# Samples' part of a depthwise convolution: taps on two engines, or one GpSimd product and one VectorE sum

## The chip, the cores and the metric

The kernel runs on one core of one Trainium2 chip. The metric is the device time of one execution in microseconds, as the median of the runs shown. The engines are TensorE (PE), VectorE (DVE), ScalarE (ACT), GpSimd (POOL) and SyncE (SP); each works through its own list of instructions in order, and they wait for each other on semaphores.

## What is computed

Two layers of a decoder trunk run on 512 prompt positions and on 8 samples of 8 positions each (576 positions in all). The change lies in layer 0, whose mixer is a convolution module over 768 channels:

```python
def conv_module(z, buf, dw, dw_b, ln_g, ln_b):
    u = z[..., :CONV_CH] * jax.nn.sigmoid(z[..., CONV_CH:])
    u_full = jnp.concatenate([buf.astype(u.dtype), u], axis=1)
    y = lax.conv_general_dilated(u_full, dw[:, None, :].astype(u.dtype), (1,), 'VALID',
                                 dimension_numbers=('NWC', 'WIO', 'NWC'),
                                 feature_group_count=CONV_CH) + dw_b.astype(u.dtype)
    y = jax.nn.silu(layernorm(y, ln_g, ln_b))
    return y, u_full[:, -(CONV_WIDTH - 1):]
```

The convolution is causal and depthwise with 31 taps: each output position is the sum of 31 products of a tap's weight with the input at 31 consecutive positions, plus a bias for the channel. The prompt starts from 30 zeros, each sample from 30 rows of its cache. All is in float32.

## The kernel before, in words

Channels lie on the 128 partitions, positions in the free dimension, so the 768 channels are six tiles of 128. For each tile c, TensorE multiplies the normalised activations with two chunks of the input weights (`product`, L1461): one for the value, one for the gate. Every chunk of weights is loaded by SP, split into a high and a low part by ScalarE (`hi`, L1063) and VectorE (`lo`, L400, called the split below), and used in three products. ScalarE takes the sigmoid (L1242), and VectorE the GLU (L674 to L677): its result goes to `uP` (30 + 512 positions) for the prompt and `uS` (8 samples of 30 + 8 positions).

The taps are shared out. TensorE takes the first 8 taps of a tile (16 of tiles 4 and 5) as products with diagonal matrices: for each tap one matmul over 512 prompt positions (L1651) and one over 64 sample positions (L1652). The diagonals come from GpSimd (`diagonals`, L2106, one select of 8 x 128 elements, two for tiles 4 and 5), which may write those of tile c only when TensorE is through the taps of tile c - 2. ScalarE adds the bias and moves both parts to `yc` (`y_begin`, L1235 and L1236). VectorE adds the other 23 (or 15) taps (`taps`, L698 for the prompt, L701 for the samples), each as multiply and add on `yc`. Every such instruction waits for the one that wrote the same part before:

```python
if j > begin:
    dve.wait_ge(vchain, steps.value() - 1)
```

The order on each engine is written out by hand. On TensorE it is products of tile c, taps of tile c - 1, and after tile 5's taps the two chunks for the cross-attention's queries (from 205.64 us). On VectorE it is `conv_tile(c)`: GLU of c, a split, the first 11 taps of tile c - 2, a split, its other 12 taps. Tiles 2 to 5 run in a hardware loop of two passes, so taps of tiles 0 to 3 lie in the loop. The taps of tiles 4 and 5 follow outside a loop, in pieces of 3, 12, 5, 5 and 5, between splits of the memory weights and the norms of the query heads (L429, L430). GpSimd works in order too: the diagonals of the six tiles, then the stores of the convolution states and the loads of the memory caches.

Of the kernel before, what the change touches and what calls it, by code (L numbers as in the profile page):

```python
# [21 lines left out]
ALU = mybir.AluOpType  # L22
ACT = mybir.ActivationFunctionType
# [3 lines left out]
AX_X = mybir.AxisListType.X  # L27

P = 128
# [26 lines left out]
def build(nc, x_prompt, x_sample, cache_conv, cache_fox_k, cache_fox_v, cache_fox_logf,  # L56
# [5 lines left out]
    SEQ, D = x_prompt.shape[1:]  # L62
    NB, NQ = x_sample.shape[:2]
    NS = NB * NQ
    T = SEQ + NS
# [3 lines left out]
    W = conv_dw.shape[1]  # L69
    H = W - 1  # L70
    CH = conv_dw.shape[2]
    KC = CH // P
# [8 lines left out]
    NM = mem_prompt.shape[1]  # L81
# [11 lines left out]
    PE_TAPS = 8  # L93
# [66 lines left out]
    with ExitStack() as ctx:  # L160
        def sem(name):
            return ctx.enter_context(nc.semaphore(name))
# [3 lines left out]
        def at(name, shape, offset, dt=F32):  # L166

            size = 4
            for n in shape[1:]:
                size *= n  # L170
            end = offset + size + (-size) % 32
            assert end <= nc.sbuf_usable_end, (name, end)
            return nc.alloc_sbuf_tensor_at(name, shape, dt, offset=offset), end
# [21 lines left out]
        V_DWB, V_LNG, V_LNB = 6 * KD, 6 * KD + KC, 6 * KD + 2 * KC  # L195
        V_MQ = 6 * KD + 3 * KC
        N_VEC = V_MQ + 4
        vec = sb("vec", [P, N_VEC])
        dw_at = top[0]
        dw = sb("dw", [P, KC, W])  # L200
# [9 lines left out]
        def memory_buffers(n, o, far, rows_at):  # L210

            b = {}
            start = o
            for name, shape in (("prob", [P, 2, 2, 512 if n else NM]), ("pT", [P, 2, 4, P]), ("km", [P, MT, MW]),
                                ("vm", [P, MT, MW]), ("kmT", [P, MP, NM]), ("qm", [P, MP, T]),
                                ("qd", [P, GS, MP, QR]), ("o", [P, MW])):
                b[name], o = at(f"{name}{n}", shape, o)
                if name == "vm":  # L220
                    parts_end = o
            end = o
            if n:
                b["mem"], rows_end = at(f"mem{n}", [P, MT, D], rows_at)
                b["stage"], _ = at(f"stage{n}", [P, 2, 2 * NM], rows_end)
                b["mH"], o = at(f"mH{n}", [P, KD, NM], start, F32R)
                b["mL"], o = at(f"mL{n}", [P, KD, NM], o, F32R)
                assert o <= parts_end
                o = far
            else:  # L230
                b["mem"], o = at(f"mem{n}", [P, MT, D], o)
                b["stage"] = tmp[:, :, 0:2 * NM]
                b["mH"], o = at(f"mH{n}", [P, KD, NM], o, F32R)
                b["mL"], o = at(f"mL{n}", [P, KD, NM], o, F32R)
            b["ks"], o = at(f"ks{n}", [P, GS, MT, MW], o)
            b["vs"], o = at(f"vs{n}", [P, GS, MT, MW], o)
            b["ksT"], o = at(f"ksT{n}", [P, GS, MP, NM], o)
            return b, end, o


        uP, o = at("uP", [P, KC, H + SEQ], BASE)
        uS, o = at("uS", [P, KC, NB, H + NQ], o)
        yc_at = o
        yc, o = at("yc", [P, KC, T], o)
        mb0, _, o0 = memory_buffers(0, o, None, None)
        ks_at = o0 - 3 * 4 * GS * MT * MW
        stP, o = at("stP", [H, CH], ks_at)
        stS, o = at("stS", [GS * H, GR, CH], o)
        usc, o = at("usc", [P, KC, NB, H], o)
        diag, o = at("diag", [P, 2, PE_TAPS, P], o)  # L250
# [3 lines left out]
        xin, o = at("xin", [P, TT + 1, D], yc_at)  # L254
        vrow, o = at("vrow", [N_VEC, P], o)
        dwrow, o = at("dwrow", [W, CH], o)
        crow, o = at("crow", [GS * H, GR, CH], o)

        gH, o = at("gH", [P, KF, T], BASE, F32R)
        gL, o = at("gL", [P, KF, T], o, F32R)  # L260

        qkT, o = at("qkT", [P, 2 * HP, T], BASE)
        vtok, o = at("vtok", [P, TT + 1, CH], o)
        lf, o = at("lf", [P, TT + 1, NH], o)
        ctok, o = at("ctok", [P, TT + 1, NH], o)
        work, o = at("work", [P, 4, (TT + 1) * NH], o)
        maskd, o = at("maskd", [P, P], o)
# [74 lines left out]
        consts1 = sem("consts1")  # L342
        vchain = sem("vchain")
        diag_ready, taps_ready, y_begun = sem("diag_ready"), sem("taps_ready"), sem("y_begun")
        ysq_used, swish_done, usc_done = sem("ysq_used"), sem("swish_done"), sem("usc_done")

        x_new, sq_done, sq_used, ss_ready = (sem(n) for n in ("x_new", "sq_done", "sq_used", "ss_ready"))
# [39 lines left out]
        def _(dve):  # L387
# [294 lines left out]
            def taps(c0, i, first, end):  # L682


                c = bass.ds(c0 + 2 * i, 1)
                y = yc[:, c, :].rearrange("p o n -> p (o n)")
                begin = 2 * PE_TAPS if c0 >= KC - 2 else PE_TAPS
                if first == begin:
                    link(nc.vector.tensor_copy(dw2[:, c0 % 2, :], dw[:, c, :].rearrange("p o w -> p (o w)")))  # L689
                    dve.wait_ge(y_begun, c0 + 1 + 2 * i)  # L690
                for j in range(first, end):
                    w = dw2[:, c0 % 2, j:j + 1]
                    uj = uP[:, c, j:j + SEQ].rearrange("p o n -> p (o n)")
                    sj = uS[:, c, :, j:j + NQ].rearrange("p o b n -> p (o b) n")
                    yp, ysm = y[:, 0:SEQ], y[:, SEQ:T].rearrange("p (b n) -> p b n", b=NB)
                    if j > begin:
                        dve.wait_ge(vchain, steps.value() - 1)
                    steps.inc(nc.vector.scalar_tensor_tensor(out=yp, in0=uj, scalar=w, in1=yp, op0=ALU.mult, op1=ALU.add))  # L698
                    if j > begin:
                        dve.wait_ge(vchain, steps.value() - 1)  # L700
                    last = nc.vector.scalar_tensor_tensor(out=ysm, in0=sj, scalar=w, in1=ysm, op0=ALU.mult, op1=ALU.add)  # L701
                    if j < W - 1:
                        steps.inc(last)
                    else:
                        last.then_inc(y_done, 1)
# [14 lines left out]
            for c in range(2):  # L720
                conv_tile(c)
            with dve.Fori(0, KC // 2 - 1) as i:
                steps.enter(i, 4 * (W - PE_TAPS))
                for c in range(2, 4):
                    conv_tile(c, i)
            steps.leave(KC // 2 - 1)
# [328 lines left out]
        def _(act):  # L1055
# [173 lines left out]
            def y_begin(c0, i=0):  # L1229

                c = c0 + 2 * i
                act.wait_ge(taps_ready, c0 + 1 + 2 * i)
                bias = vec[:, bass.ds(V_DWB + c0 + 2 * i, 1)]
                y = yc[:, bass.ds(c, 1), :].rearrange("p o n -> p (o n)")
                nc.scalar.activation(y[:, 0:SEQ], ps[:, 4 * (c0 % 2), 0:SEQ], ACT.Identity, bias=bias)  # L1235
                nc.scalar.activation(y[:, SEQ:T], ps[:, 4 * (c0 % 2) + 1, 0:NS], ACT.Identity, bias=bias).then_inc(y_begun, 1)  # L1236

            def gate(c0, i=0):
                act.wait_ge(w_used, 2 * c0 + 2 + 4 * i)
# [189 lines left out]
        def _(pe):  # L1429
# [211 lines left out]
            def taps(c0, i=0):  # L1641

                pe.wait_ge(u_done, c0 + 1 + 2 * i)
                pe.wait_ge(diag_ready, c0 + 1 + 2 * i)
                c = bass.ds(c0 + 2 * i, 1)
                n = 2 * PE_TAPS if c0 >= KC - 2 else PE_TAPS
                for j in range(n):
                    uj = uP[:, c, j:j + SEQ].rearrange("p o n -> p (o n)")
                    sj = uS[:, c, :, j:j + NQ].rearrange("p o b n -> p (o b) n")
                    w = (diag, diag2)[j // PE_TAPS][:, c0 % 2, j % PE_TAPS]  # L1650
                    nc.tensor.matmul(ps[:, 4 * (c0 % 2), 0:SEQ], w, uj, start=(j == 0), stop=(j == n - 1))  # L1651
                    mm = nc.tensor.matmul(ps[:, 4 * (c0 % 2) + 1, 0:NS].rearrange("p (b n) -> p b n", b=NB), w, sj,  # L1652
                                          start=(j == 0), stop=(j == n - 1))
                mm.then_inc(taps_ready, 1)
            conv_tile(0, ready=(a_ready, 0))
            pe.wait_ge(tr_free, tr[0])
# [400 lines left out]
        def _(pool):  # L2057
# [44 lines left out]
            def diagonals(c):  # L2102
                if c >= 2:
                    pool.wait_ge(taps_ready, c - 1)
                for n in range(2 if c >= KC - 2 else 1):
                    last = nc.gpsimd.affine_select(  # L2106
                        out=(diag, diag2)[n][:, c % 2],
                        in_=dw[:, c, n * PE_TAPS:(n + 1) * PE_TAPS].unsqueeze(2).broadcast_to([P, PE_TAPS, P]),
                        compare_op=ALU.is_equal, fill=0.0, base=0, pattern=[[0, PE_TAPS], [-1, P]], channel_multiplier=1)
                last.then_inc(diag_ready, 1)  # L2110
            memory(0)
            pool.wait_ge(tr_free, marks["start"])
            for c in range(KC):
                diagonals(c)
            pool.wait_ge(tr_free, marks["conv states"])
            store(new_conv_p[0, 0], stP[:])
            for G in range(GR):
# [125 lines left out]
```

## Time and profile before

| | us |
|---|---|
| median of 3 runs | 2062.54 (2060.16 to 2063.29) |
| the profiled execution | 2061.77 |
| its span, first to last instruction | 2060.1 |
| TensorE busy in the span | 1828.9 |
| VectorE busy | 964.4 |
| ScalarE busy | 541.7 |
| GpSimd busy | 125.8 |

The convolution lies between about 60 and 270 us of the span. Busy shares of the whole span are averages over stages with different limits, so this stretch is read by itself.

### The profile page before, as it was taken

How to read it: one execution, taken by the hardware profiler on the slowest of the kernel's cores; microseconds unless marked ns; L12 is line 12 of the kernel's file. 1: busy time of each engine (PE TensorE's matmuls, PEld its weight loads, DVE VectorE, ACT ScalarE, POOL GpSimd, SP SyncE). 2: the span in 40 equal slices, each digit the busy share in tenths (PEclk: the TensorE clock that was granted, in tenths of full speed). 3: DMA queues.
4: the chain of work that ended last, by engine and by line, in shares of the span. 5: the costliest groups of instructions: out<-in, count | busy, mean ns of one | idle time of the engine just before them, and what ended most of it. 6: DMA issues, size and time to landing. Idle time of an engine off the chain costs nothing.

```text
span 2060.1 us, 36026 instructions
## 1 busy us (share of the span) xinstructions
PE 1828.9 (89%) x13959; PEld 1588.1 (77%) x13959; DVE 964.4 (47%) x1532; ACT 541.7 (26%) x901; POOL 125.8 (6%) x267
## 2 busy tenths in 40 slices
PE   5999565899999999799877898988979899999998
PEld 4876434889999999799754555555549799999997
DVE  5397875443333222477554655566533533333222
ACT  3211223232222211243321333333322322222110
POOL 1000000000000000244210000000000000000000
PEclk9999866999999999999986999999989999999999
DMA  3211121222222322223352577777862122223221
GB/s 116 62 42 31 31 88 47 76 62 82 83 84 84 94 85 76 67 67 79 99 173 65 161 246 245 246 246 256 266 220 82 57 83 84 83 82 93 75 84 60
DMA packets 239464, 224.68 MB, mean 109 GB/s; under 512 B 12114, under 2 KB 199588, under 8 KB 239354
## 3 DMA queue, kind: packets, MB, share of 16 engines
q1 hardware_dynamic: 229168, 200.83, 31.9%
q0 software_dynamic: 8768, 19.09, 2.9%
q10 hardware_dynamic: 1418, 3.29, 0.5%
q8 instruction: 69, 1.13, 0.2%
q14 instruction: 41, 0.34, 0.1%
HBM read 215.37 MB, written 7.80 MB: 108 GB/s over the span
## 4 chain that ended last, share of the span: by engine, by line
PE 77%; DVE 14%; ACT 4%; issue 2%; DMA 1%; ACTq 0%; SPq 0%; DVEq 0%; POOL 0%
PE ps L1461 55%; PE ps L1816 4%; PE ps L1651 3%; PE ps L1832 2%; PE ps L1863 2%; PE ps L1443 1%; DVE tmp L419 1%; PE ps L1837 1%; DVE yc L698 1%; PE ps L1907 1%; DVE aL L423 1%; DVE prob L921 1%; DVE rb L429 1%; DVE rb L414 1%; PE ps L1923 1%
## 5 line engine op out<-in xcount | busy, mean ns | idle before, releaser
L1461 PE MATMUL ps<-aH,wH 128*128 128x288 f32 x2224 | 488.1, 301 | 50.0 <-DVE aL L423 34.5
L1461 PE MATMUL ps<-aL,wH 128*128 128x288 f32 x2224 | 480.9, 298 | 0.0
L1461 PE MATMUL ps<-aH,wL 128*128 128x288 f32 x2224 | 480.8, 298 | 0.0
L1461 PEld LDWEIGHTS ps<-aH,wH 128*128 128x128 f32 x2224 | 362.7, 191 | 59.3 <-issue 35.6
L400 DVE TENSOR_TENSOR wL<-raw,wH 128x1024 fp32r<-128x1024 f32 (+1 forms) x179 | 232.0, 1296 | 339.2 <-ACT wH L1063 336.1
L1461 PEld LDWEIGHTS ps<-aH,wL 128*128 128x128 f32 x2224 | 363.0, 191 | 0.0
L1461 PEld LDWEIGHTS ps<-aL,wH 128*128 128x128 f32 x2224 | 363.0, 191 | 0.0
L1063 ACT ACTIVATE wH<-raw 128x1024 fp32r<-128x1024 f32 (+1 forms) x179 | 199.0, 1112 | 409.2 <-PE ps L1461 359.6
L1461 PE MATMUL ps<-gH,wH 128*128 128x288 f32 x704 | 151.9, 297 | 4.8 <-DVE gL L616 4.8
L1461 PE MATMUL ps<-gH,wL 128*128 128x288 f32 x704 | 151.6, 296 | 0.0
L1461 PE MATMUL ps<-gL,wH 128*128 128x288 f32 x704 | 151.6, 296 | 0.0
L1816 PE MATMUL ps<-ident,kring 128*128 128x128 f32 x768 | 117.7, 292 | 21.8 <-ACT kT L1339 10.7
L1816 PEld LDWEIGHTS ps<-ident,kring 128*128 128x128 f32 x768 | 86.3, 146 | 61.4 <-issue 33.4
L612 DVE TENSOR_TENSOR tmp<-ps,sq 128x576 f32<-128x576 f32 x44 | 33.3, 758 | 181.7 <-PE ps L1461 181.7
L1461 PEld LDWEIGHTS ps<-gH,wH 128*128 128x128 f32 x704 | 113.4, 189 | 5.3 <-DVE gL L616 5.3
L1461 PEld LDWEIGHTS ps<-gH,wL 128*128 128x128 f32 x704 | 113.4, 189 | 0.0
L1461 PEld LDWEIGHTS ps<-gL,wH 128*128 128x128 f32 x704 | 113.3, 189 | 0.0
L1185 ACT ACTIVATE gH<-tmp 128x576 f32 (+1 forms) x44 | 30.2, 686 | 249.8 <-DVE tmp L612 249.8
L698 DVE SCALAR_TENSOR_TENSOR yc<-uP,dw,yc (+1 forms) x122 | 92.8, 761 | 1.7 <-DVE dw L689 1.2
L588 DVE TENSOR_TENSOR xT<-xT,ps 128x576 f32<-128x576 f32 (+1 forms) x32 | 24.2, 755 | 147.3 <-PE ps L1461 147.3
L899 DVE COPY kT<-ps 128x512 f32<-128x512 f32 x96 | 66.1, 688 | 52.2 <-PE ps L1816 50.0
L1339 ACT ACTIVATE kT<-ps 128x512 f32<-128x512 f32 x96 | 56.9, 593 | 120.3 <-PE ps L1816 120.2
(302 smaller groups left out, 1916.4 us busy)
## 6 DMA issues: line engine op xcount, KB each, us to landing
kring<-in_cache_fox_k_dram SPq DMA_DIRECT2D x128, 384.0 KB, 3.8
vring<-in_cache_fox_v_dram SPq DMA_DIRECT2D x128, 384.0 KB, 4.0
raw<-in_w_gate_up_dram SPq DMA_DIRECT2D x88, 512.0 KB, 3.7
raw<-in_w_down_dram SPq DMA_DIRECT2D x32, 704.0 KB, 4.5
raw<-in_fox_w_in_dram SPq DMA_DIRECT2D x21, 512.0 KB, 3.9
raw<-in_w_out_dram SPq DMA_DIRECT2D x16, 512.0 KB, 3.7
raw<-in_conv_w_in_dram SPq DMA_DIRECT2D x14, 512.0 KB, 3.8
raw<-in_w_mem_kv_dram SPq DMA_DIRECT2D x8, 512.0 KB, 3.6
```

The lines of the kernel that those rows point to most:

```text
L400: nc.vector.tensor_tensor(wL[s][:, 0:size], raw[:, s, 0:size], wH[s][:, 0:size].bitcast(F32), ALU.subtract).then_inc(lo_done, 1)
L612: nc.vector.tensor_tensor(halves(tmp[:, f0 % 2]), acc(2 * (f0 % 2) + 1), halves(sq[:, f0 % 2]), ALU.mult).then_inc(g_done, 1)
L698: steps.inc(nc.vector.scalar_tensor_tensor(out=yp, in0=uj, scalar=w, in1=yp, op0=ALU.mult, op1=ALU.add))
L899: nc.vector.tensor_copy(kT[:, n % 2, 2 * g:2 * g + 2, :].rearrange("p a n -> p (a n)"), ps[:, 5, :]).then_inc(yg_v, 1)
L1063: nc.scalar.activation(wH[s][:, 0:size], raw[:, s, 0:size], ACT.Copy).then_inc(hi_done, 1)
L1185: nc.scalar.activation(gH[:, f, :].rearrange("p o n -> p (o n)"), tmp[:, f0 % 2], ACT.Copy).then_inc(gH_done, 1)
L1339: nc.scalar.activation(kT[:, n % 2, 2 * g:2 * g + 2, :].rearrange("p a n -> p (a n)"), ps[:, 4, :], ACT.Copy).then_inc(yg_a, 1)
L1461: mm = nc.tensor.matmul(ps[:, 2 * slot + h, 0:HT], weights[:, w], a[:, k0 + k, h * HT:(h + 1) * HT], start=(first and k == 0 and weights i ...
L1651: nc.tensor.matmul(ps[:, 4 * (c0 % 2), 0:SEQ], w, uj, start=(j == 0), stop=(j == n - 1))
L1816: mm = nc.tensor.transpose(ps[:, 4 + G % 2, x * P:(x + 1) * P], kring[n % RING][:, pp, hp * P:(hp + 1) * P], ident[:])
L1832: nc.tensor.matmul(ps[QR * j:QR * j + QR, bank, 0:KEYS], qx[:, q, 2 * j + odd, :], kT[:, K_, 2 * j + odd, :], start=(odd == 0), stop=False ...
L1863: mm = nc.tensor.matmul(ps[QR * j:QR * j + QR, 3, 0:4 * DH], pTs[:, k, QR * j:QR * j + QR], vring[m % RING][:, pp, 4 * DH * j:4 * DH * (j ...
```

## The change

The samples' part leaves TensorE, ScalarE's start and VectorE's taps. GpSimd multiplies, for each channel tile, all 31 windows of all 64 sample positions with the 31 weights in one instruction (64 x 31 products), copies the bias beside them as a 32nd element, and VectorE sums each row of 32 in one reduction, which stands just ahead of the last prompt tap. The product buffer `uw` is single and lies where the attention's weights come later, so the product of tile c waits for the sum of tile c - 1. In GpSimd's list the diagonals of tile c + 1 stand ahead of the product of tile c. VectorE's prompt taps now wait for the prompt tap just before them, with no sample tap in between.

```diff
+        uw, _ = at("uw", [P, NB, NQ, W + 1], o)
...
-                    sj = uS[:, c, :, j:j + NQ].rearrange("p o b n -> p (o b) n")
-                    yp, ysm = y[:, 0:SEQ], y[:, SEQ:T].rearrange("p (b n) -> p b n", b=NB)
+                    yp = y[:, 0:SEQ]
+                    if j == W - 1:
+                        dve.wait_ge(uw_done, c0 + 1 + 2 * i)
+                        nc.vector.tensor_reduce(y[:, SEQ:T], uw[:].rearrange("p b q w -> p (b q) w"), AX_X, ALU.add).then_inc(uw_used, 1)
                     if j > begin:
-                        dve.wait_ge(vchain, steps.value() - 1)
-                    steps.inc(nc.vector.scalar_tensor_tensor(out=yp, in0=uj, scalar=w, in1=yp, op0=ALU.mult, op1=ALU.add))
-                    if j > begin:
-                        dve.wait_ge(vchain, steps.value() - 1)
-                    last = nc.vector.scalar_tensor_tensor(out=ysm, in0=sj, scalar=w, in1=ysm, op0=ALU.mult, op1=ALU.add)
+                        dve.wait_ge(vchain, steps.value())
+                    last = nc.vector.scalar_tensor_tensor(out=yp, in0=uj, scalar=w, in1=yp, op0=ALU.mult, op1=ALU.add)
...
-                nc.scalar.activation(y[:, 0:SEQ], ps[:, 4 * (c0 % 2), 0:SEQ], ACT.Identity, bias=bias)
-                nc.scalar.activation(y[:, SEQ:T], ps[:, 4 * (c0 % 2) + 1, 0:NS], ACT.Identity, bias=bias).then_inc(y_begun, 1)
+                nc.scalar.activation(y[:, 0:SEQ], ps[:, 4 * (c0 % 2), 0:SEQ], ACT.Identity, bias=bias).then_inc(y_begun, 1)
...
-                    nc.tensor.matmul(ps[:, 4 * (c0 % 2), 0:SEQ], w, uj, start=(j == 0), stop=(j == n - 1))
-                    mm = nc.tensor.matmul(ps[:, 4 * (c0 % 2) + 1, 0:NS].rearrange("p (b n) -> p b n", b=NB), w, sj,
-                                          start=(j == 0), stop=(j == n - 1))
+                    mm = nc.tensor.matmul(ps[:, 4 * (c0 % 2), 0:SEQ], w, uj, start=(j == 0), stop=(j == n - 1))
...
+            def sample_windows(c):
+                pool.wait_ge(u_done, c + 1)
+                if c:
+                    pool.wait_ge(uw_used, c)
+                x = uS[:, c, :, 0:NQ]
+                windows = bass.AP(tensor=x.tensor, offset=x.offset, ap=[list(x.ap[0]), list(x.ap[1]), [1, NQ], [1, W]])
+                nc.gpsimd.tensor_tensor(uw[:, :, :, 0:W], windows, dw[:, c, :].unsqueeze(1).unsqueeze(1).broadcast_to([P, NB, NQ, W]),
+                                        ALU.mult)
+                bias = vec[:, V_DWB + c:V_DWB + c + 1].unsqueeze(2).broadcast_to([P, NB, NQ])
+                last = nc.gpsimd.tensor_copy(uw[:, :, :, W:W + 1].rearrange("p b q o -> p b (q o)"), bias)
+                last.then_inc(uw_done, 1)
+            diagonals(0)
             for c in range(KC):
-                diagonals(c)
+                if c + 1 < KC:
+                    diagonals(c + 1)
+                sample_windows(c)
```

## Rows read from the trace of the kernel before

**Rows 1.** Stages by windows: length, busy time by engine, granted clock, DMA.

```profile
111.77:157.05 45.28, 43.31 (x257) 35.35 (x257) 41.44 (x86) 7.10 (x10) 3.64 (x4) 1.00 0.13 36
```

**Rows 2.** Chain that ended last: start us, us, what.

```profile
60.11 19.45 PE ps L1461 x144
...
187.35 0.91 PE ps L1651 x2
...
205.64 6.67 PE ps L1461 x48
```

**Rows 3.** Timeline of VectorE: start us, us, instruction [idle before].

```profile
133.97 1.07 DVE L689 COPY dw<-dw 128x31 f32 x1
135.30 1.29 DVE L698 SCALAR_TENSOR_TENSOR yc<-uP,dw,yc  x1 [0.26 <-DVE dw L689]
...
156.40 1.11 DVE L701 SCALAR_TENSOR_TENSOR yc<-uS,dw,yc  x1
157.43 1.59 DVE L698 SCALAR_TENSOR_TENSOR yc<-uP,dw,yc  x1
...
183.60 0.45 DVE L674 TENSOR_TENSOR uP<-ps,sq 128x288 f32 x1
...
184.27 0.21 DVE L677 TENSOR_TENSOR uS<-ps,sq 128x64 f32 x1
...
213.49 1.23 DVE L400 TENSOR_TENSOR wL<-raw,wH 128x1024 fp32r<-128x1024 f32 x1 [17.40 <-ACT wH L1063]
```

**Rows 4.** Timeline of TensorE in tile 0's taps; two records make one matmul.

```profile
80.43 1.08 PE L1651 MATMUL ps<-uP,diag 128*128 128x512 f32 x2
81.34 0.34 PE L1652 MATMUL ps<-uS,diag 128*128 128x64 f32 x2
81.51 1.07 PE L1651 MATMUL ps<-uP,diag 128*128 128x512 f32 x2
```

**Rows 5.** Timeline of ScalarE behind those taps.

```profile
88.79 0.31 ACT L1236 ACTIVATE yc<-ps,vec 128x64 f32<-128x64 f32 x1
```

**Rows 6.** Timeline of VectorE: splits, and taps in the loop.

```profile
68.51 1.23 DVE L400 TENSOR_TENSOR wL<-raw,wH 128x1024 fp32r<-128x1024 f32 x1
...
106.66 0.75 DVE L698 SCALAR_TENSOR_TENSOR yc<-uP,dw,yc  x1
107.33 0.28 DVE L701 SCALAR_TENSOR_TENSOR yc<-uS,dw,yc  x1
107.56 0.75 DVE L698 SCALAR_TENSOR_TENSOR yc<-uP,dw,yc  x1
...
119.63 1.23 DVE L400 TENSOR_TENSOR wL<-raw,wH 128x1024 fp32r<-128x1024 f32 x1 [3.16 <-ACT wH L1063]
```

**Rows 7.** Timeline of VectorE in layer 1's loop over query and key heads.

```profile
933.37 0.82 DVE L430 SCALAR_TENSOR_TENSOR qkT<-tmp,vec,rb 128x576 f32 x1 [0.15 <-DVE rb L429]
```

**Rows 8.** Timeline of VectorE behind the loop.

```profile
226.40 0.74 DVE L698 SCALAR_TENSOR_TENSOR yc<-uP,dw,yc 128x512 f32<-128x512 f32 x1
...
227.26 0.74 DVE L698 SCALAR_TENSOR_TENSOR yc<-uP,dw,yc 128x512 f32<-128x512 f32 x1
...
228.12 3.74 DVE L429 RECIPROCAL rb<-rb 128x576 f32<-128x576 f32 x1
231.90 0.82 DVE L430 SCALAR_TENSOR_TENSOR qm<-tmp,vec,rb 128x576 f32<-128x576 f32 x1
```

**Rows 9.** Groups of VectorE by line and form: busy us, mean ns, idle before.

```profile
L967 DVE TENSOR_REDUCE stat<-S 96x1 f32<-96x2112 f32 x8 | 18.7, 2342 | 0.0
```

**Rows 10.** Timeline of GpSimd: one select, and both selects of tile 5.

```profile
88.24 1.09 POOL L2106 TENSOR_SCALAR_AFFINE_SELECT diag<-dw 128x1024 f32<-128x1024 f32 x1 [43.60 <-PE ps L1652]
...
156.14 2.34 POOL L2106 TENSOR_SCALAR_AFFINE_SELECT diag<-dw 128x1024 f32<-128x1024 f32 x2 [20.09 <-PE ps L1652]
```

**Rows 11.** Groups of GpSimd by line and form: busy us, mean ns, idle before.

```profile
L2199 POOL COPY rx<-rtok 128x192 f32<-128x192 f32 x64 | 22.3, 350 | 387.8 <-PE ps L1837 319.3 <-PE ps L1847 38.7 <-DVE rtok L889 29.7
```

**Rows 12.** Stages by windows, a stretch behind an idle TensorE; columns as in rows 1.

```profile
232.80:239.20 6.40, 6.34 (x17) 4.81 (x18) 4.32 (x2) 1.69 (x2) 0.00 (x0) 0.60 0.21 82
```

More of the change, by code:

```diff
@@ L244, in build @@
         yc, o = at("yc", [P, KC, T], o)
+        uw, _ = at("uw", [P, NB, NQ, W + 1], o)
         mb0, _, o0 = memory_buffers(0, o, None, None)
+        assert NB * NQ * (W + 1) <= 2 * 2 * NM + 2 * 4 * P
         ks_at = o0 - 3 * 4 * GS * MT * MW
@@ L344, in build @@
         diag_ready, taps_ready, y_begun = sem("diag_ready"), sem("taps_ready"), sem("y_begun")
+        uw_done, uw_used = sem("uw_done"), sem("uw_used")
         ysq_used, swish_done, usc_done = sem("ysq_used"), sem("swish_done"), sem("usc_done")
@@ L722, in _ @@
             with dve.Fori(0, KC // 2 - 1) as i:
-                steps.enter(i, 4 * (W - PE_TAPS))
+                steps.enter(i, 2 * (W - PE_TAPS))
                 for c in range(2, 4):
@@ L1648, in taps @@
                     uj = uP[:, c, j:j + SEQ].rearrange("p o n -> p (o n)")
-                    sj = uS[:, c, :, j:j + NQ].rearrange("p o b n -> p (o b) n")
                     w = (diag, diag2)[j // PE_TAPS][:, c0 % 2, j % PE_TAPS]
-                    nc.tensor.matmul(ps[:, 4 * (c0 % 2), 0:SEQ], w, uj, start=(j == 0), stop=(j == n - 1))
-                    mm = nc.tensor.matmul(ps[:, 4 * (c0 % 2) + 1, 0:NS].rearrange("p (b n) -> p b n", b=NB), w, sj,
-                                          start=(j == 0), stop=(j == n - 1))
+                    mm = nc.tensor.matmul(ps[:, 4 * (c0 % 2), 0:SEQ], w, uj, start=(j == 0), stop=(j == n - 1))
                 mm.then_inc(taps_ready, 1)
```

## The prediction, made before the changed kernel ran

> **What bounds the kernel now.** The stages table by windows comes first: in 111.8 to 157.1 us TensorE is busy 43.3 of 45.3 us, VectorE 41.4 and GpSimd 3.6 [rows 1]. So two engines are nearly full in the stretch that the change touches, and the reader should ask of each edit which of the two it relieves. The chain of waits says TensorE: between 60 and 212 us it goes through its products and taps; channel tile 5's 16 taps begin at 187.4 and the next weight product at 205.64 [rows 2]. The timelines of the engines then show how close VectorE is behind. Its GLU of tile 5 starts at 183.60, behind the last tap of tile 2 [rows 3], and tile 5's taps on TensorE need that GLU: it is done some 3 us ahead of 187.4. Later VectorE waits 17.4 us, until 213.49, for the split of chunk 14, which waits for TensorE's product after 205.64 [rows 3]. From 213.5 to 270 VectorE itself sets the pace: TensorE waits for the splits that stand between its taps.
>
> **Taps on TensorE.** Two taps of the prompt start 1.08 us apart, the sample part starting 0.91 after the first and giving way 0.17 later [rows 4]. Alone, a tap should take 0.86 to 0.91; I take 0.88, so 0.20 saved on each of 64 taps. ScalarE's start of the sample part, 0.31 us [rows 5], falls away six times; as it overlaps the one before it I count 0.2.
>
> **Taps on VectorE.** In the loop a large tap lasts 0.75 us, the small one starts 0.67 after it, and the next large one 0.90 after the first [rows 6]. A dependent instruction in another loop (reciprocal, then multiply) starts 0.15 us after its producer ended [rows 7], outside a loop 0.04 (228.12 + 3.74 to 231.90 [rows 8]). 0.75 + 0.15 = 0.90: in the loop it is the wait of each large tap for the one before that sets the pace, and the small tap runs inside it. The new code keeps this wait, so 92 small taps in the loop go for nothing. The other 30 taps are paced at 0.86 (226.40 to 227.26 [rows 8]); they fall to 0.74 + 0.04 = 0.78. The sum over taps, 64 x 32 elements, is nearest to a reduce of 2112 elements, 2.34 us [rows 9]; scaled and overlapped by its neighbour as taps are, 2.2. It stands ahead of the last tap, so that one starts 0.67 + 2.2 after the last but one, in place of 0.90; the missing small tap at the end gives 0.2 back. In the loop a tile gets 1.8 us longer. Outside, the pieces of tiles 4 and 5 change by -0.35 (3 taps), +1.05 (12 taps and the sum), -0.5, -0.5 (5 taps each) and +1.55 (5 taps and the sum): +1.25 together.
>
> **The product on GpSimd.** It has 64 x 31 = 1984 elements from two operands. The trace of before has no two-operand instruction there. The select of 1024 elements takes 1.09 us undisturbed [rows 10], 1.06 ns an element; if the second operand is free that makes 2.1 us, if each operand costs that much 4.2. The copy of 192 elements at 350 ns [rows 11] is 1.8 ns an element, nearer the upper end: I take 4.2 and keep 2.1. The bias copy of 64 elements is set at 0.3, near that copy. The Trainium skill (GPSIMD Engine Reference, sections Performance versus the Vector engine and Engine selection) advises against elementwise work with two inputs on this engine and measured 4497 ns for 2048 elements; as an estimate that is 4.36 us here, and the sum below would be 0.8 us more.
>
> **What the product does to VectorE.** While the selects of 156.14 to 158.48 ran [rows 10], a small tap took 1.11 in place of 0.28 us and a large one 1.59 in place of 0.75 [rows 3]: an instruction of VectorE stood still for 0.84 us of each select of 1.09. At 133.97 and 135.30 a copy and a tap lost 0.9 and 0.54 in the same way [rows 3]. So I count VectorE's taps, splits and small copies as held for the whole product; GLU, which reads one operand from PSUM, is taken to run on.
>
> **Where each product falls.** Product c waits for the sum of tile c - 1, so it starts when VectorE has ended that tile's taps, and GLU and the split come next. Product 0 falls beside the split at 68.51, whose chunk TensorE needs at 73.1 (the third of three products that take 19.45 us from 60.11 [rows 2, 6]): 0 to 1.0 us, taken as 0.5.
>
> Split 8 on VectorE at 119.63 [rows 6] waits for TensorE, which by then has saved 16 taps and two starts: -3.2 - 0.4 + 0.5 = -3.1. From there to GLU 5 come three sums, +5.4; products 1 and 2, each 4.2 less 0.95 of GLU plus 0.3 for the copy, +7.1; and the selects, which took 3.1 in the taps of tile 1 (0.9 + 0.54 + 0.83 + 0.84), and now take 0.85 (one) and 1.7 (two) there and in the next tile, -0.55. GLU 5 moves by +8.85, to 192.45.
>
> The new order on GpSimd puts the diagonals of tile 5 behind product 3, and that behind the sum of tile 2. They follow GLU 5's start by 0.1 (tap ends), 4.2, 0.3 and 2.2 (two selects), and by turns that VectorE takes in between (a split 1.2, a tap 0.75); I take 1.2 of these 2.0. That is 200.45, so tile 5's taps on TensorE start 13.0 later than 187.4. They save 3.2, the start 0.2. TensorE has by then stood some 12 us; after such a stop, at 232.8 to 239.2, the granted clock was 0.60 [rows 12], between its levels of 1.2 and 2.4 GHz, which there cost about 2.5 us; I take 2.0. Split 14 thus comes 11.6 later, at 225.1, with VectorE idle before it.
>
> From there on all is on the path. The second half of tile 3's taps: +1.8. Product 4 beside the first taps of tile 4: 4.2 + 0.3. Taps outside the loop: +1.25. Product 5 beside split 16, for which TensorE waits: 4.5. Sum: 11.6 + 1.8 + 4.5 + 1.25 + 4.5 = +23.7 us. GpSimd's stores and loads behind the products, from 266 us on, wait for marks that shift along; the buffer of the product is that of the attention's weights, first written after 285 us, so nothing new waits there. The profiled execution took 2061.8 us for a span of 2060.1, and the median is 2062.5; the sum is made on 2061.8: **2085.5 us**.
>
> With the product at 2.1 us five products and product 0 give 11 back: 2074.5, and 2072.5 with a full clock. With 6 us it is 2094.5.
>
> **Rivals.**
>
> The engines don't hold each other. For it: the selects' delay was seen with one-operand instructions of about a microsecond only. Against: all four stalls above agree. Then GLU 5 moves by -3.6 + 5.4 - 0.55 = +1.25, the diagonals of tile 5 follow at 191.65, the taps start 4.2 late and end 0.8 late, and 1.8 + 1.25 come behind: +3.9, and +5.9 with a slow clock: 2065.7 to 2067.7. Chance 9 in 100.
>
> TensorE's saving reaches the end (faster). 64 x 0.20 + 6 x 0.2 = 14.0 less, and the 3.05 of sums behind 213: 2050.8. For it: the chain is on TensorE up to 212, and VectorE has 17.4 us of waiting to give. Against: that wait comes after GLU 5, and TensorE would want GLU 5 10.6 us earlier, near 176.8, when even today it ends at 184.5. It decides from the point at which VectorE reaches GLU 5 3.8 us earlier than now (-3.8 - 3.4 + 3.05 = -4.1, the 0.2%); at a pace of 0.90 a tap it gets later by 1.25 even where the product holds nothing. Chance 4.
>
> The product takes 6 us or more, because its windows are short rows of 31 elements that overlap: from 2094.5 on. Chance 6; no row shows such a form.
>
> **How the numbers follow.** The likeliest case, held ports and a product of 2 to 6 us, has 81 in 100 and alone spans 2070 to 2094. The range reaches down to the case without the hold: 2066 to 2095. A measurement of this kernel tells about 0.2% (4.1 us) from no change. Slower by more: 81 + 6 and, of the case without the hold, near that line, 4: 0.91. Within: 0.05. Faster: 0.04.
>
> **What would show it.** Right: GpSimd's products of about 4 us, each beside one VectorE instruction longer by about as much; in the loop large taps still 0.90 apart; reduces of 2.2 to 2.3 us; TensorE's wait ahead of tile 5's taps ended by a GpSimd select, near 200 us; split 14 near 225. Wrong: taps of normal length beside the product (no hold), taps 0.79 apart in the loop, a product under 2 us, or tile 5's taps before 188.

## The result and the profile after

The changed kernel takes 2084.78 us in the median of 4 runs (2080.53 to 2088.06), the kernel before 2061.35 beside it: a ratio of 1.0114, with a 95% interval of 1.0087 to 1.0141. Run again (below) it took 2083.6, 1.0096 [1.0079, 1.0114]. It is slower by 22 to 23 us, well over the 0.2% that a measurement can tell; 2085.5 had been predicted. The profiled execution took 2082.06 us, its span 2080.5.

The page of the changed kernel shows DMA alone in its chain, so the order of the work is read from the timelines. First GpSimd's, with the products, the bias copies and the diagonals:

```profile
68.52 4.14 POOL L2117 TENSOR_TENSOR uw<-uS,dw 128x1984 f32<-128x1984 f32 x1 [23.82 <-DVE uS L680]
72.60 1.29 POOL L2120 COPY uw<-vec 128x64 f32<-128x64 f32 x1
...
159.55 4.46 POOL L2117 TENSOR_TENSOR uw<-uS,dw 128x1984 f32<-128x1984 f32 x1 [22.94 <-DVE yc L700]
...
189.40 4.43 POOL L2117 TENSOR_TENSOR uw<-uS,dw 128x1984 f32<-128x1984 f32 x1 [21.68 <-DVE yc L700]
193.78 1.28 POOL L2120 COPY uw<-vec 128x64 f32<-128x64 f32 x1
194.96 2.58 POOL L2104 TENSOR_SCALAR_AFFINE_SELECT diag<-dw 128x1024 f32<-128x1024 f32 x2
235.04 4.42 POOL L2117 TENSOR_TENSOR uw<-uS,dw 128x1984 f32<-128x1984 f32 x1 [37.50 <-DVE yc L700]
...
265.08 4.52 POOL L2117 TENSOR_TENSOR uw<-uS,dw 128x1984 f32<-128x1984 f32 x1 [25.38 <-DVE yc L700]
```

A product takes 4.14 to 4.57 us. The 5 products behind the first start when VectorE's sum (L700) frees the buffer, and the diagonals of tile 5 (194.96) stand behind the product of 189.40. VectorE's timeline beside them:

```profile
104.72 0.75 DVE L703 SCALAR_TENSOR_TENSOR yc<-uP,dw,yc  x1 [0.38 <-DVE dw L692]
105.62 0.75 DVE L703 SCALAR_TENSOR_TENSOR yc<-uP,dw,yc  x1
...
157.12 2.28 DVE L700 TENSOR_REDUCE yc<-uw 128x2048 f32 x1
...
160.99 4.10 DVE L403 TENSOR_TENSOR wL<-raw,wH 128x1024 fp32r<-128x1024 f32 x1
...
189.83 0.45 DVE L677 TENSOR_TENSOR uP<-ps,sq 128x288 f32 x1
...
221.86 1.23 DVE L403 TENSOR_TENSOR wL<-raw,wH 128x1024 fp32r<-128x1024 f32 x1 [15.60 <-ACT wH L1065]
...
235.47 4.03 DVE L692 COPY dw<-dw 128x31 f32<-128x31 f32 x1
...
265.51 5.17 DVE L403 TENSOR_TENSOR wL<-raw,wH 128x1024 fp32r<-128x1024 f32 x1
...
289.36 0.68 DVE L476 TENSOR_REDUCE stat<-sq 128x8 f32<-128x512 f32 x1
```

Each product has one long VectorE instruction beside it: a split of 4.08 to 5.17 where an undisturbed one takes 1.23, or a copy of 31 elements of 4.03. The GLU, which starts inside the product, keeps its 0.45 [rows 3]. Large taps in the loop still start 0.90 apart [rows 6]. The last row follows VectorE's last tap and serves below as the mark of the convolution's end: 289.36, so +19.3 against the same instruction in VectorE's timeline of the kernel before:

```profile
270.04 0.68 DVE L473 TENSOR_REDUCE stat<-sq 128x8 f32<-128x512 f32 x1
```

TensorE's timeline shows the taps of tiles 4 and 5 and the next weight product; the last row, from the list of its waits between 60 and 290 us, sums those for the diagonals:

```profile
173.87 13.90 PE L1651 MATMUL ps<-uP,diag 128*128 128x512 f32 x32
197.69 15.56 PE L1651 MATMUL ps<-uP,diag 128*128 128x512 f32 x32 [9.92 <-POOL diag L2104]
214.02 0.52 PE L1462 MATMUL ps<-aH,wH 128*128 128x288 f32 x2 [0.78 <-ACT yc L1237]
...
PE ps L1651 <- POOL diag L2104: 9.9, 1, 9.9
```

A tap is 13.90 / 16 = 0.87 us, where it was 1.08 with its sample part [rows 4]. But tile 5's taps start 10 us later than before [rows 2], and end there with the slower rate of 15.56 for 16. The windows of the changed kernel (columns as in rows 1), over those taps and over the 60 us behind the convolution, show the granted clock as the last figure but two; the third row is the same stretch of the kernel before. The 0.90 is a mean: in the first 4 us of these taps the granted clock was 0.60, between its levels of 1.2 and 2.4 GHz, and then 1.00.

```profile
197.69:213.25 15.56, 15.55 (x32) 6.59 (x32) 7.16 (x10) 0.00 (x0) 0.00 (x0) 0.90 0.01 5
...
289.36:349.32 59.96, 38.98 (x194) 24.77 (x194) 39.86 (x86) 19.33 (x53) 4.17 (x5) 0.67 0.20 62
...
270.04:330.00 59.96, 38.49 (x211) 23.49 (x211) 40.53 (x87) 19.52 (x53) 4.42 (x6) 0.70 0.21 68
```

### The profile page after: what moved, and what is told of

The parts are those of the page before. It is cut to its first block and busy times, and to the rows that moved or that the text cites. A ratio compares the mean times of both kernels' runs of the same rounds, so it can differ in the third digit from the quotient of the medians.

```text
span 2080.5 us, 35485 instructions
## 1 busy us (share of the span) xinstructions
PE 1819.6 (87%) x13831; PEld 1575.0 (76%) x13831; DVE 979.0 (47%) x1416; ACT 540.1 (26%) x895; POOL 159.0 (8%) x279
## 5 line engine op out<-in xcount | busy, mean ns | idle before, releaser
L403 DVE TENSOR_TENSOR wL<-raw,wH 128x1024 fp32r<-128x1024 f32 (+1 forms) x179 | 248.7, 1389 | 330.5 <-ACT wH L1065 327.4
L1814 PE MATMUL ps<-ident,kring 128*128 128x128 f32 x768 | 117.2, 291 | 22.0 <-ACT kT L1340 10.7
```

What stands on the lines that cost most here:

```text
L403: nc.vector.tensor_tensor(wL[s][:, 0:size], raw[:, s, 0:size], wH[s][:, 0:size].bitcast(F32), ALU.subtract).then_inc(lo_done, 1)
L1814: mm = nc.tensor.transpose(ps[:, 4 + G % 2, x * P:(x + 1) * P], kring[n % RING][:, pp, hp * P:(hp + 1) * P], ident[:])
```

## The experiments

Three questions were put: is it the product's reading that holds VectorE; what do the sums and the place in GpSimd's queue cost; and can the idea pay where VectorE waits anyway. In the code below "..." stands for what is left out, and short lines may be joined in one. The time of the kernel before was 2061.91 us (15 runs) beside the first four and 2061.32 (23 runs) beside the last four.

| kernel | median us | ratio to before | convolution's end (profile) |
|---|---|---|---|
| changed, again | 2083.60 | 1.0096 [1.0079, 1.0114] | 290.48 |
| diagonals of tile 5 first | 2081.03 | 1.0084 [1.0067, 1.0101] | 283.85 |
| written, not read | 2069.23 | 1.0031 [1.0011, 1.0051] | 276.82 |
| no product, no sum | 2047.67 | 0.9914 [0.9887, 0.9941] | 256.58 |
| two buffers | 2071.45 | 1.0046 [1.0031, 1.0061] | 279.48 |
| last tiles only | 2052.29 | 0.9956 [0.9940, 0.9971] | 260.32 |
| before, loop written out | 2061.71 | 0.9994 [0.9981, 1.0006] | 269.69 |
| changed, loop written out | 2074.92 | 1.0067 [1.0049, 1.0084] | 282.92 |

**The changed kernel again.** The same code, as the partner of the next three.

> The changed kernel itself, for a comparison on the same chip as the next three. Theory (VectorE is held for the length of each GpSimd product, and the diagonals of tile 5 queue behind product 3): 2080 to 2088 us, the products at 4.4 us each, and beside each of them one VectorE instruction that is 3 to 4 us longer than its like. If the delay came from where the products happened to fall in one execution, another execution would show other VectorE instructions lengthened, and by other amounts.

The products again took 4.4 to 4.6 us, with the same instructions long beside them; the end of the convolution stood at 290.48.

**Written, not read.** GpSimd writes the buffer and as many bytes beside it, 3.75 us in all where a product and its copy take 4.7 to 5.9, and reads nothing; the samples' part of the convolution is thus left out of the result:

```diff
-                x = ...; windows = ...
-                nc.gpsimd.tensor_tensor(uw[:, :, :, 0:W], windows, dw[:, c, :]...broadcast_to([P, NB, NQ, W]), ALU.mult)
-                bias = ...
-                last = nc.gpsimd.tensor_copy(uw[:, :, :, W:W + 1]..., bias)
+                spare = ...
+                nc.gpsimd.memset(uw[:, :, :, 0:W], 0.0)
+                nc.gpsimd.memset(spare[:, :, :, 0:W], 0.0)
+                last = nc.gpsimd.memset(uw[:, :, :, W:W + 1], 0.0)
```

> The product and the copy of the bias are replaced by three memsets of the same sizes (two of 1984 elements, one of 64), which write SBUF and read nothing; the sample columns of the convolution are then zero. Waits, order and the sums on VectorE stay. GpSimd should be busy near 4 us per tile as before. Theory of the hold: no VectorE instruction is lengthened; GLU 5 comes about 6 us earlier, tile 5's taps about 8, and the two holds behind 230 us (3.9 each) vanish: 14 to 17 us faster than the changed kernel, near 2066. Rival (order, waits and sums make the loss, the port nothing): within 3 us of the changed kernel.

GpSimd's and VectorE's timelines of this kernel, and the start of tile 5's taps on TensorE:

```profile
156.44 1.75 POOL L2116 MEMSET uw<- 128x1984 f32 x1 [22.91 <-DVE yc L700]
158.13 1.75 POOL L2117 MEMSET mem<- 128x1984 f32 x1
...
157.92 1.22 DVE L403 TENSOR_TENSOR wL<-raw,wH 128x1024 fp32r<-128x1024 f32 x1
159.06 0.86 DVE L692 COPY dw<-dw 128x31 f32 x1
...
228.56 1.33 DVE L692 COPY dw<-dw 128x31 f32<-128x31 f32 x1
...
190.38 15.96 PE L1651 MATMUL ps<-uP,diag 128*128 128x512 f32 x32 [9.29 <-POOL diag L2104]
```

The split keeps its 1.22 us in the middle of the writes; beside a product it took 4.10. So it is not GpSimd's being busy that holds the split, but its reading, or what goes with a product; no run reads the same operands without multiplying, but the selects, which read one operand, hold VectorE too [rows 3, 10]. The difference is 14.4 us of the median (2083.60 - 2069.23) and 12.5 to 13.7 at the convolution's end; of this 2.1 is not the hold, but the diagonals of tile 5 that follow the shorter work sooner (190.38 is 5.8 behind the GLU, 197.69 was 7.9). The copy of 31 elements is not spared: it lasts 0.86 until 159.92, when the write that began at 158.13 is over, and four such copies on VectorE's path (0.90, 0.86, 1.33 and 1.17, at 131.53, 159.06, 228.56 and 257.97) lose 3.6 us together. That no VectorE instruction would be lengthened was thus a miss. The Trainium skill (SBUF — State Buffer, section Who interferes with whom) says that a VectorE instruction with two SBUF inputs contends with a GpSimd instruction that reads SBUF and not with one that only writes, while copies can enter a mode that contends with any. The split's rows agree; which mode the copy was in no run tells.

**No product, no sum.** GpSimd's work for the samples shrinks to one small write of zeros in place of their result, VectorE's sums go, and so does the wait of product c for sum c - 1:

```diff
-                        nc.vector.tensor_reduce(y[:, SEQ:T], uw[:]..., AX_X, ALU.add).then_inc(uw_used, 1)
...
-                if c:
-                    pool.wait_ge(uw_used, c)
...
-                nc.gpsimd.tensor_tensor(...)
...
-                last = nc.gpsimd.tensor_copy(...)
+                last = nc.gpsimd.memset(yc[:, c, SEQ:T], 0.0)
```

> The sample part is left out: GpSimd writes zeros into its 64 columns, there is no product and no sum. What is left of the change is what it takes away from TensorE, ScalarE and VectorE. Theory: in the loop the pace of VectorE's taps stays at 0.90, so GLU 5 gets only about 4 us earlier than in the kernel before and TensorE waits for it; chunk 12 about 10 us earlier, 2.5 more from the taps outside the loop: 13 us faster than the kernel before, near 2048.5. Rival (TensorE's saving of 12 to 15 us reaches the end in full and VectorE's small taps were a cost in the loop too, 0.1 us or more each): 20 us or more faster than before, and large taps 0.79 apart in the loop.

VectorE's timeline (loop taps, and the GLU of tile 5) and TensorE's start of tile 5's taps:

```profile
103.69 0.75 DVE L702 SCALAR_TENSOR_TENSOR yc<-uP,dw,yc  x1 [0.38 <-DVE dw L692]
104.59 0.75 DVE L702 SCALAR_TENSOR_TENSOR yc<-uP,dw,yc  x1
...
177.59 0.45 DVE L677 TENSOR_TENSOR uP<-ps,sq 128x288 f32 x1
...
178.52 15.70 PE L1650 MATMUL ps<-uP,diag 128*128 128x512 f32 x32 [2.18 <-DVE uS L680]
```

The saving without its price is 14.2 us in the median, 13.5 at the convolution's end. This and the two kernels above split the bill at that end: -13.5 for the sample taps left out, +20.2 (256.58 to 276.82) for the sums, what waits for them on GpSimd and the copies held by the plain writes (3.6, as above), +12.5 to 13.7 for the reading and the bias copies: +19.3 to 20.4. Of the 20.2, the GLU of tile 5 gives 184.62 - 177.59 = 7.0, the diagonals' place behind the write 4.8 more (tile 5's taps 190.38 against 178.52), and what follows 8.4.

**Diagonals of tile 5 first.** GpSimd writes them ahead of product 3 and of the wait for its buffer:

```diff
-                if c + 1 < KC:
+                if c + 1 < KC - 1:
                     diagonals(c + 1)
+                if c == KC - 3:
+                    diagonals(KC - 1)
                 sample_windows(c)
```

> Only the diagonals of tile 5 are moved ahead of product 3 on GpSimd. Theory: tile 5's taps on TensorE then start when its GLU is done, near 191 to 192 us in place of 197.7, and TensorE's clock drops less in them; the two selects now hold VectorE in tile 2's taps by 1 to 2 us; net 5 to 7 us faster than the changed kernel, 2075 to 2078 for an execution that would take 2082. Rival (the order on GpSimd costs nothing, GLU 5 alone is late): within 2 us of the changed kernel.

GpSimd's timeline (four selects in a row), then TensorE's:

```profile
165.04 5.57 POOL L2104 TENSOR_SCALAR_AFFINE_SELECT diag<-dw 128x1024 f32<-128x1024 f32 x4
...
191.86 15.70 PE L1651 MATMUL ps<-uP,diag 128*128 128x512 f32 x32 [4.95 <-DVE uS L680]
208.34 0.53 PE L1462 MATMUL ps<-aH,wH 128*128 128x288 f32 x2 [0.78 <-ACT yc L1237]
```

TensorE's wait is now ended by the GLU, its taps start 5.8 us earlier, and the convolution ends 5.5 to 6.6 earlier, as expected. Two expectations missed. The taps of tile 5 are no faster: 15.70 at a granted clock of 0.89 behind a stop of 4.95 us, where the changed kernel has 15.56 and 0.90 behind 9.92. And the medians differ by 2.6 only, with intervals that overlap. The profiled executions of the two differ by 6.75 (2070.68 and 2077.43), as their ends of the convolution do, but the other four of this kernel took 2080.5 to 2082.1. Where these lost it is not settled, since they have no profile.

**Two buffers.** Products go to two buffers in turn, and the diagonals stand where they were first ready:

```diff
-                if c:
-                    pool.wait_ge(uw_used, c)
+                if c >= 2:
+                    pool.wait_ge(uw_used, c - 1)
+                to = uw2 if c % 2 else uw
...
+            diagonals(1); sample_windows(0)
+            diagonals(2); sample_windows(1)
+            diagonals(3); diagonals(4); sample_windows(2)
+            diagonals(5)
+            for c in range(3, KC): sample_windows(c)
```

> The changed kernel with two product buffers taken in turn, so that product c waits for the sum of tile c - 2 and no longer for that of tile c - 1, and with the diagonals of the later tiles put ahead of products 2 and 3. All arithmetic stays. Theory (a product costs what it holds on VectorE, and what it keeps from TensorE's diagonals, so its place decides its price): product 4 falls near 190 us, into VectorE's wait for split 14, and the copy of 31 elements at 235 us (4.03) is back near 0.2; tile 5's taps on TensorE start near 191 in place of 197.7; the last tap on VectorE ends near 279 in place of 289 to 290; about 10 us faster than the changed kernel (ratio 0.995), still some 10 slower than before. Rival (the sums and the small gaps are the price, the place of the products is not): within 3 us of the changed kernel, last tap near 288.

GpSimd's timeline, VectorE's, and TensorE's taps of tile 5:

```profile
88.52 4.22 POOL L2120 TENSOR_TENSOR mem<-uS,dw 128x1984 f32<-128x1984 f32 x1
...
190.14 4.44 POOL L2120 TENSOR_TENSOR uw<-uS,dw 128x1984 f32<-128x1984 f32 x1 [23.16 <-DVE yc L702]
...
229.44 4.12 DVE L693 COPY dw<-dw 128x31 f32<-128x31 f32 x1
...
259.58 1.22 DVE L404 TENSOR_TENSOR wL<-raw,wH 128x1024 fp32r<-128x1024 f32 x1
...
191.51 15.70 PE L1653 MATMUL ps<-uP,diag 128*128 128x512 f32 x32 [1.97 <-DVE uS L681]
```

The times are as expected: a ratio of 1.0046 where the changed kernel had 1.0096 and 1.0114, so 10 to 14 us less, and the end at 279.48. One row was not: the copy of 31 elements is still held, now by product 5, and the split near 260 is the one that is free. The diagonals' new place alone ended at 283.85 in the kernel above; of the 4.4 us beyond that, this split gives 3.9 (1.22 for 5.16). One held instruction fewer on the path is what counts.

**Both loops written out.** VectorE's loop over tiles 2 to 5 is unrolled, once in the kernel before and once in the changed one:

```diff
-            for c in range(2):
+            for c in range(KC):
                 conv_tile(c)
-            with dve.Fori(0, KC // 2 - 1) as i:
-                ...
-                for c in range(2, 4):
-                    conv_tile(c, i)
```

> Control: the kernel before with VectorE's conv loop written out and nothing else. Theory (in the loop the wait of a large tap for the one before sets 0.90; outside it a large and a small tap in turn fill 0.86): taps of tiles 0 to 3 at 0.86, and since GLU 5 waits for TensorE's side too, 0 to 4 us less, about 2061. Rival: the pace stays at 0.90, 0 us.

> The changed kernel with VectorE's conv loop written out and nothing else. Theory (a large tap alone is 0.74 long and waits 0.15 in the loop but 0.04 outside, so leaving the small taps out pays only outside the loop): large taps at 0.78 in place of 0.90 in tiles 0 to 3, GLU 5 some 6 us earlier than 189.8, the last tap 5 to 8 us earlier than 289 to 290, time about 2077 (ratio to before 1.007). Rival (the pace of 0.90 is not the loop's): 0.90 as before and within 2 us of the changed kernel.

VectorE's timelines, of the kernel before written out (two rows of taps, the GLU of tile 5 and split 14) and of the changed kernel written out (ten large taps, and its GLU of tile 5):

```profile
105.33 0.75 DVE L698 SCALAR_TENSOR_TENSOR yc<-uP,dw,yc 128x512 f32<-128x512 f32 x1
...
106.19 0.75 DVE L698 SCALAR_TENSOR_TENSOR yc<-uP,dw,yc 128x512 f32<-128x512 f32 x1
...
180.26 0.46 DVE L674 TENSOR_TENSOR uP<-ps,sq 128x288 f32<-128x288 f32 x1
...
213.53 1.23 DVE L400 TENSOR_TENSOR wL<-raw,wH 128x1024 fp32r<-128x1024 f32 x1 [21.46 <-ACT wH L1058]
```

```profile
104.96 7.84 DVE L703 SCALAR_TENSOR_TENSOR yc<-uP,dw,yc 128x512 f32<-128x512 f32 x10
...
184.19 0.45 DVE L677 TENSOR_TENSOR uP<-ps,sq 128x288 f32<-128x288 f32 x1
```

In the kernel before the pace goes from 0.90 to 0.86, the GLU of tile 5 comes 3.3 us earlier, and nothing comes of it: VectorE's wait for split 14 grows from 17.4 to 21.46, since TensorE decides there. In the changed kernel the pace goes from 0.90 to 0.78: 0.04 of a tap's 0.12 is the loop's own, as in the kernel before, and 0.08 is what the loop kept from the change. The GLU comes 5.6 earlier, the convolution ends 6.4 to 7.6 earlier, and the ratio is 1.0067, 6 to 10 us less. That the loop sets the pace of 0.90 is thereby shown; the kernel without product and sum kept 0.90 in the loop as well.

**Last tiles only.** The kernel before with the loop written out, where only tiles 4 and 5 get the product and the sum. Both products come after the last GLU, both sums in VectorE's wait ahead of split 14:

```diff
# VectorE, in conv_tile(KC - 1), behind the first taps of tile 3
+                if c0 == KC - 1:
+                    for n, src in enumerate((uw[:], uw2)):
+                        dve.wait_ge(uw_done, n + 1)
+                        nc.vector.tensor_reduce(yc[:, KC - 2 + n, SEQ:T], src..., AX_X, ALU.add)
# GpSimd, behind all diagonals
+            pool.wait_ge(u_done, KC)
+            for c, to in ((KC - 2, uw), (KC - 1, uw2)):
...
+                nc.gpsimd.tensor_tensor(to[:, :, :, 0:W], windows, dw[:, c, :]..., ALU.mult)
+                nc.gpsimd.tensor_copy(to[:, :, :, W:W + 1]..., bias).then_inc(uw_done, 1)
```

> The kernel before, where only channel tiles 4 and 5 get the product and the sum over taps: both products after the last GLU, in two buffers, both sums in VectorE's wait ahead of split 14; tiles 0 to 3 keep their sample taps on both engines. VectorE's conv loop is written out, as in the control beside it. Theory (the idea is sound where VectorE and GpSimd wait anyway): TensorE's taps of tiles 4 and 5 take 3.4 us less each, split 14 falls at 206.6 in place of 213.5, the last tap ends near 260.3 in place of 270.0, about 2052 in all, 9 to 10 us less than before (ratio 0.995). Rival (a product costs more than it saves wherever it stands): the products hold the taps of tile 3, split 14 not before 211, the time at 2058 to 2066.

VectorE's timeline, with GpSimd's first product behind its first row, and TensorE's taps of tiles 4 and 5 in one row:

```profile
181.44 1.23 DVE L403 TENSOR_TENSOR wL<-raw,wH 128x1024 fp32r<-128x1024 f32 x1
...
181.49 5.09 POOL L2135 TENSOR_TENSOR uw<-uS,dw 128x1984 f32<-128x1984 f32 x1 [21.94 <-DVE uS L680]
...
182.58 4.04 DVE L692 COPY dw<-dw 128x31 f32<-128x31 f32 x1
...
187.32 4.17 DVE L713 SCALAR_TENSOR_TENSOR yc<-uS,dw,yc 128x64 f32<-128x64 f32 x1
...
200.00 2.28 DVE L730 TENSOR_REDUCE yc<-uw 128x64 f32<-128x2048 f32 x1
202.20 2.28 DVE L730 TENSOR_REDUCE yc<-mem 128x64 f32<-128x2048 f32 x1
206.49 1.23 DVE L403 TENSOR_TENSOR wL<-raw,wH 128x1024 fp32r<-128x1024 f32 x1 [2.01 <-ACT wH L1074]
...
170.23 27.63 PE L1665 MATMUL ps<-uP,diag 128*128 128x512 f32 x64
```

The products hold VectorE here as elsewhere (4.04 and 4.17), but that time and the sums come out of the wait, of which 2.01 us is left. TensorE has its 32 taps in 27.63 with no stop between, split 14 comes 7.0 us earlier [rows 3], and the kernel takes 9.0 us less than the one before, where writing the loop out alone gives nothing. This version beats both kernels.

## Why the prediction was right

The direction, its cause and the path held, and so did what was to show it right; split 14, put near 225, came 3 us earlier. The single prices were too high, and that the median fell within 1 us of the forecast is luck, as the sum below shows.

**Taps.** TensorE's tap alone: 0.87 for 0.88. The small taps in the loop went for nothing, as said, and the loop written out shows that the loop was the cause. The sum takes 2.28 us; it and its neighbours cost a tile 1.77 in the loop, 1.8 predicted. The taps outside came to -0.34, +1.09, -0.47, -0.48 and +1.58, together +1.4 for +1.25.

**The product.** 4.42 us in the mean of six for the 4.2 taken from between two far bounds. The estimate of 4.36 from the Trainium skill (GPSIMD Engine Reference, Performance versus the Vector engine) is nearer.

**The hold.** Each price was somewhat too high. In the loop 2.9 to 3.0 us (4.23 and 4.10 less 1.23) was lost per product and not 3.55: the product starts in the last tap, 1.44 us ahead of the split (159.55 to 160.99), where 0.95 had been counted as hidden. Products 4 and 5 cost 3.86 and 3.95 for 4.5 each. The bias copy was no part of it: held in its turn, it lasts 1.29 while the split goes on.

**GLU of tile 5.** 189.83 for 192.45. Split 8 lay where it was predicted (116.63 for 116.5). From there to the GLU it took 73.20 us in place of 63.97, so 9.2 more in place of 11.95. The two holds were 1.2 too dear. Of the other 1.5 the rows give 0.9 to the selects: two taps from 135.93 took 2.11 and eleven from 165.62 took 10.69, where undisturbed ones take 1.65 and 9.69, so with the copies between they cost 1.6 and not the 2.55 left standing. Another 0.4 is the small tap that is missing ahead of the split in the middle of tiles 1 and 2, 0.19 each, for which the sum has no term.

**Tile 5's taps.** 7.9 us behind the GLU for the 8.0 predicted, ended by a GpSimd select as said; the order on GpSimd was the cause, as diagonals first shows. The slow clock cost 15.56 - 13.90 = 1.7 for 2.0 at 0.90; in the second profile 16.68, so 2.8, at 0.84. The prediction laid this to a stop of some 12 us; the stop was 9.9, and stops of 1.97, 2.18 and 4.95 in the kernels above cost 1.8 as well (15.70, at 0.89). Split 14 came at 221.86 for 225.1.

**The sum.** To the convolution's end: 8.4 at split 14, then 1.77 + 3.86 + 1.4 + 3.95 = 11.0, together 19.4, where 19.3 was measured (20.4 in the second profile), for the 23.7 predicted. The terms were thus 3.3 to 4.4 us too high, most of it at split 14 (8.4 for 11.6). The median met the forecast all the same, since the medians differ by 23.4 and 21.7. What lies behind the convolution, span less the mark, took 1785.3 to 1791.2 us in the ten profiled executions: 1790.1 in the kernel before and 1791.2 with its loop written out, 1791.1 in the changed one and 1785.3 in its second profile. So the profiles show no cost of the change there, and executions of one kernel differ there by more than the sum was off. The granted clock over the first 60 us of it was 0.70 in the kernel before, 0.67 in the changed one and 0.73 in its second profile, and the eight executions of the changed kernel run from 2077.43 at a mean clock of 0.939 to 2088.06 at 0.933. Only one execution of each four has a profile, so where the others took their time stays open.

**The rivals.** Without the hold: 2065.7 to 2067.7 had been worked out, and with the write-only stand-in it was 2069.23, with tile 5's taps at 190.38 for 191.65. At the convolution's end that is +6.8 (276.82 for 270.04) where +3.9 to 5.9 had been worked out; the copies of 228.56 and 257.97, held by the writes, make 2.2 of it. So the calculation was near, and what failed was its condition. TensorE's saving reaching the end: 14.0 us had been put on it, and 14.2 came with neither product nor sums, but not by that road, so that the two agree is chance. Split 14 came 10.7 earlier there (202.84), with a wait of 2.18 for the GLU and the slow clock in tile 5's taps, and 2.8 came from VectorE's taps behind it. What the saving lost to, at the convolution's end, were the sums, the queue behind them and the held copies (20.2) more than the reading (12.5 to 13.7).

## What to carry to other kernels

Work given to GpSimd that reads SBUF is not free for VectorE because another engine does it: here each product held a split, a tap or a copy of VectorE for 3 to 4 of its 4.4 us (the GLU ran on), and that cost nothing only where VectorE was to wait anyway. So first look for such a wait and put only as much there as fits. Before counting on fewer instructions, see whether those that go were hidden in a wait between dependent ones (in the loop 92 small taps were), and then see what stands behind each new instruction in its engine's queue. An edit that loses as a whole may pay on the part of its work that falls into slack: two of six tiles gave 9.0 us.

## What the runs showed of the hardware

A held split ended 1.08 us after the GpSimd product, a little less than the 1.23 that it lasts by itself: the split of 160.99 ended at 165.09, the product at 164.01, and the other four beside a product in the changed kernel give the same 1.08. The two engines change turns: the bias copy of 64 elements behind the product lasts 1.29 beside a split and 0.29 where the held copy had only 0.17 us of work:

```profile
239.41 0.29 POOL L2120 COPY uw<-vec 128x64 f32<-128x64 f32 x1
```

Which of the two is held went by which started first: the product of 68.52 held the split that came 0.05 us behind it (5.17), but with the last tiles only the split of 181.44 began 0.05 us ahead of the product of 181.49 and kept its 1.23, and the product took 5.09 in place of 4.42. A copy of 31 elements, 0.17 us long by itself, stood still for 4.03 beside a product, and to the end of a plain write too; a split beside that write did not. TensorE's granted clock fell in tile 5's taps behind a stop of 1.97 us as behind one of 9.92 (0.89 and 0.90 over 16 taps), and stayed at 1.00 where the 32 taps of tiles 4 and 5 followed each other without a stop.
